# Small levels of a delta rule's inverse: the first product in 64x64 blocks, masked levels laid out wide

## The edit

For the steps after 0, ScalarE cuts out the two 64x64 diagonal blocks in place of four 32x32 ones. GpSimd masks them in two operations: level 0 (`firsts`, 64 wide) and levels 1 to 4 (`later_levels`, 64 wide). The masks are loaded again in this width at the start of the stage. The first product of levels 1 to 4 is one product per 64x64 block. VectorE adds the two halves of level 0 together first. The wide levels do not fit beside the other small tiles, so they lie where `oacc`, the turned keys and values, or a slot of the ring are free; z is therefore loaded back only after level 4 of step 4.

```diff
@@ -1035,8 +1035,17 @@
                 out.append(a.rearrange("p (a b c) -> p a b c", a=shape[0], b=shape[1]) if len(shape) == 3 else a.rearrange("p (a b) -> p a b", a=shape[0]))
             return out
 
-        masks = [small_masks[:, d, :, :] for d in range(2)]
-        ALs, ACs = two_small(LS, HEADS, SM), two_small(HEADS, SM)
+        masks = two_small(LS, 1, 2 * SM)
+        firsts, ACs = two_small(HEADS, 2 * SM), two_small(HEADS, 2 * SM)
+
+        def later_levels(s, d):
+            if s <= NTC:
+                a = oacc[:, 2 * d:2 * d + 2, :]
+            elif s < LAST:
+                a = (kT, vT)[d][:, 0:NTC, :]
+            else:
+                a = m.ring[:, 0, 2 * d * W4:(2 * d + 2) * W4].rearrange("p (c f) -> p c f", c=2)
+            return a.rearrange("p c f -> p (c f)").rearrange("p (a b c) -> p a b c", a=LS - 1, b=HEADS)
         Uc, Vc = ([two_small(HEADS, SM) for _ in range(2)] for _ in range(2))
         Vq, Qs = two_small(HEADS, 2 * SM), two_small(HEADS, 2 * SM)
         ident, own_half = two_small(HEADS, SM)
@@ -1053,6 +1062,7 @@
         (turned, copied, past_done, past_scaled, vb_made, vb_ready, vn_done, vn_ready, sm_done, out_done, state_ready, state_order, first_kept) = sem(
             "kv_turned", "kv_copied", "past_done", "past_scaled", "vb_made", "vb_ready", "vn_done", "vn_ready", "state_sum_done", "out_done", "state_ready", "state_order", "first_kept")
         gb_here = sem(*[f"gate_rows_here{i}" for i in range(4)])
+        masks_here = sem("wide_masks_here")
         z_here, y_here, z_ready, o_added, o_squared, o_rooted, o_inverse, inner_scaled, inner_ready, outer_scaled, outer_ready, y_turned, y_copied = sem(
             "z_here", "y_here", "z_ready", "o_added", "o_squared", "o_rooted", "o_inverse", "inner_scaled", "inner_ready", "outer_scaled", "outer_ready", "gdn_turned", "gdn_copied")
         inner_tiles, outer_tiles = (1, 2), (NT - 1, 0)
@@ -1066,7 +1076,6 @@
         kept_block = lambda i: heads3(m.ring[:, 0, :][:, i * W4:(i + 1) * W4])
         KK = lambda c: kept_block(c - NTC) if c >= NTC else front["kept"][c]
         kw = lambda s, d: AD[s % 2][d] if s else front["key_weights"][d]
-        levels = lambda s, d: ALs[d] if s else front["levels"][d]
         QM = lambda s, d: masked_queries[d] if s in FRESH else kept_block(NT + 2 * (s - NT) + d)
         later = lambda s: LAST + NTC - s
         flat = lambda a: a[:, :, :].rearrange("p h f -> p (h f)")
@@ -1101,12 +1110,12 @@
                         src = S["gates"].rearrange("r t -> (r t)")[r * P:(r + HEADS) * P]
                         sp.dma_start(flat(gb[s % 2][d]), src.partition_broadcast(P)).then_inc(gb_here[2 * (s % 2) + d], 16)
 
+                for d, first in enumerate(("lower0", "upper0")):
+                    at = len(CONST_NAMES) + SEG_NAMES.index(first)
+                    for i in range(2):
+                        sp.dma_start(masks[d][quad(i), :, 0, :], m.const_dram[quad(i), at:at + LS, quad(i)]).then_inc(masks_here, 16)
                 for s in range(1, 4):
                     gate_rows(s)
-                sp.wait_ge(prepared, 2 * NTC)
-                for t in range(NT):
-                    sp.wait_ge(m.z_parked[t], 16)
-                    sp.dma_start(z(t), S["z"][:, t, :]).then_inc(z_here, 16)
                 gate_rows(4)
                 for d in range(2):
                     sp.wait_ge(q_done, step(0, NL, d) + 1)
@@ -1114,6 +1123,10 @@
                 sp.wait_ge(m.mod_stored, 16)
                 m.load_until(sp, m.out1[1] + 1)
                 gate_rows(5)
+                for d in range(2):
+                    sp.wait_ge(q_done, step(LAST - 1, LS - 1, d) + 1)
+                for t in range(NT):
+                    sp.dma_start(z(t), S["z"][:, t, :]).then_inc(z_here, 16)
                 sp.wait_ge(prepared, 2 * CHUNKS)
                 sp.dma_start(cols[:, 0:HEADS, :], S["y"]).then_inc(y_here, 16)
                 sp.wait_ge(y_here, 16)
@@ -1170,8 +1183,18 @@
                     pool.wait_ge(cut_out, 2 * (s - 1) + d + 1)
                     if s > 1:
                         pool.wait_ge(q_done, step(s - 1, LS - 1, d) + 1)
-                    pool.tensor_tensor(ALs[d], ACs[d].unsqueeze(1).to_broadcast([P, LS, HEADS, SM]),
-                                       masks[d].unsqueeze(2).to_broadcast([P, LS, HEADS, SM]), ALU.mult).then_inc(al_ready, 1)
+                    if s == 1 and d == 0:
+                        pool.wait_ge(masks_here, 64)
+                        for t in range(NT):
+                            pool.wait_ge(m.z_parked[t], 16)
+                    if s == NTC + 1:
+                        pool.wait_ge(prepared, 2 * NTC)
+                        pool.wait_ge(vb_made, 2 * NTC)
+                    if s == LAST:
+                        pool.wait_ge(kept_weighed, kept_at(LAST, 1))
+                    pool.tensor_tensor(firsts[d], ACs[d], masks[d][:, 0, :, :].to_broadcast([P, HEADS, 2 * SM]), ALU.mult)
+                    pool.tensor_tensor(later_levels(s, d), ACs[d].unsqueeze(1).to_broadcast([P, LS - 1, HEADS, 2 * SM]),
+                                       masks[d][:, 1:, :, :].to_broadcast([P, LS - 1, HEADS, 2 * SM]), ALU.mult).then_inc(al_ready, 1)
 
                 def queries(s):
 
@@ -1255,9 +1278,12 @@
                         pe.wait_ge(far_spread, 2 * s + d + 1)
                     out = small_bank(d, 0, SM if L <= LS else 2 * SM)
                     for h in range(HEADS):
-                        if L < LS:
+                        if L < LS and s:
+                            for a in (quad(0), quad(1)):
+                                mm = pe.matmul(out[a, h, :], later_levels(s, d)[a, L - 1, h, :], Uc[s % 2][d][a, h, :], start=True, stop=True)
+                        elif L < LS:
                             for b in range(P // SM):
-                                mm = pe.matmul(out[blk(b), h, :], levels(s, d)[blk(b), L, h, :], Uc[s % 2][d][blk(b), h, :], start=True, stop=True)
+                                mm = pe.matmul(out[blk(b), h, :], front["levels"][d][blk(b), L, h, :], Uc[s % 2][d][blk(b), h, :], start=True, stop=True)
                         elif L == LS:
                             for p in range(2):
                                 a, b = row_of(d, p), col_of(d, p)
@@ -1481,8 +1507,8 @@
                     wait_key_weights(act, s, d)
                     if s > 1:
                         act.wait_ge(al_ready, 2 * (s - 2) + d + 1)
-                    for b in range(P // SM):
-                        ins = act.activation(ACs[d][blk(b), :, :], AD[s % 2][d][blk(b), :, blk(b)], ACT.Copy)
+                    for a in (quad(0), quad(1)):
+                        ins = act.activation(ACs[d][a, :, :], AD[s % 2][d][a, :, a], ACT.Copy)
                     ins.then_inc(cut_out, 1)
 
                 def scale_past(s, d):
@@ -1595,7 +1621,9 @@
                     if s >= 2:
                         dve.wait_ge(half_spread, 2 * (s - 2) + d + 1)
                         dve.wait_ge(rest_spread, 2 * (s - 2) + d + 1)
-                    inv.then(dve.tensor_tensor(Vc[s % 2][d], ident, levels(s, d)[:, 0, :, :], ALU.subtract))
+                    if s:
+                        inv.then(dve.tensor_tensor(Uc[s % 2][d], firsts[d][:, :, 0:SM], firsts[d][:, :, SM:], ALU.add))
+                    inv.then(dve.tensor_tensor(Vc[s % 2][d], ident, Uc[s % 2][d] if s else front["levels"][d][:, 0, :, :], ALU.subtract))
                     dve.transpose(Uc[s % 2][d].rearrange("p h f -> p (h f)"), Vc[s % 2][d].rearrange("p h f -> p (h f)")).then_inc(first_ready, 1)
 
                 def next_level(s, L, d):
```

## What the kernel has to compute

```python
a_mat = jnp.where(strict, jnp.einsum("nbhid,nbhjd->nbhij", kb, kc) * decay, 0.0)
eye = jnp.eye(C, dtype=jnp.float32)
t_inv = lax.linalg.triangular_solve(eye + a_mat, jnp.broadcast_to(eye, a_mat.shape),
                                    left_side=True, lower=True, unit_diagonal=True)
u = t_inv @ (vc * bc[..., None])
w = t_inv @ (kb * jnp.exp(gcum)[..., None])
```

## Where the time went without the edit

| what | value |
|---|---|
| median of 3 runs | 2669.92 us (2668.04 to 2674.45) |
| profiled execution, its own time | 2669.59 us |
| its span in the trace | 2667.8 us |
| PE busy | 2508.5 us (94%) |
| DVE / ACT / POOL busy | 919.3 / 662.5 / 248.7 us |
| granted TensorE clock, mean | 0.978 |

### Its profile

The page is one execution under the profiler, slowest core; times in us unless marked ns, Lnnn a source line. Parts: engine busy times, 40 slices in busy tenths (PEclk is TensorE's granted clock), DMA queues, the critical chain, the costliest instruction groups (busy, mean ns, idle before and its releaser), DMA issues. The chain is left out here.

```text
span 2667.8 us, 40911 instructions
## 1 busy us (share of the span) xinstructions
PE 2508.5 (94%) x16808; PEld 1266.1 (47%) x16808; DVE 919.3 (34%) x2052; ACT 662.5 (25%) x1377; POOL 248.7 (9%) x241
## 2 busy tenths in 40 slices
PE   7999899899999999999999989998998999999997
PEld 3554686433433334445544444443357654434443
DVE  2657354412211121567553100013526572210004
ACT  4423884410110011333211111112334221111111
POOL 0100364200000000000100000001004110000001
PEclk9999899999999999999999999999998999999999
DMA  8315304899999983101489999996005159999997
GB/s 319 122 41 187 117 11 153 363 386 429 427 430 430 429 332 139 32 0 64 197 342 399 428 428 428 428 423 239 24 1 199 50 225 387 428 427 429 427 429 288
DMA packets 118013, 736.40 MB, mean 276 GB/s; under 512 B 29127, under 2 KB 32483, under 8 KB 78288
## 3 DMA queue, kind: packets, MB, share of 16 engines
q1 hardware_dynamic: 106656, 703.78, 64.6%
q0 software_dynamic: 7488, 29.10, 2.7%
q10 hardware_dynamic: 3696, 1.06, 0.2%
HBM read 708.11 MB, written 32.55 MB: 278 GB/s over the span
## 5 line engine op out<-in xcount | busy, mean ns | idle before, releaser
L2695 PE MATMUL bank<-ring,expert_in 128*64 128x512 f32 (+1 forms) x1840 | 445.3, 613 | 36.4 <-DMA ring<-in_moe_w_up_dram 17.3
L2695 PEld LDWEIGHTS bank<-ring,expert_in 128*64 128x64 f32 (+1 forms) x1840 | 140.3, 132 | 266.9 <-issue 266.7
L2713 PE MATMUL bank<-ring,hidden_T 128*64 128x512 f32 (+1 forms) x896 | 228.5, 597 | 4.7 <-ACT hidden_T L2571 2.7
L2422 DVE TENSOR_TENSOR hidden<-silu_gate,bank 128x512 f32<-128x512 f32 x32 | 33.8, 1056 | 550.9 <-PE bank L2695 450.8
L1989 PE MATMUL bank<-ring,expert_in 128*64 128x512 f32 x768 | 169.8, 598 | 4.8 <-DMA ring<-in_w_gate_dram 4.8
L2666 PE MATMUL bank<-onehot,x_part 128*128 128x128 bf16 x2880 | 170.5, 219 | 0.0
L2666 PEld LDWEIGHTS bank<-onehot,x_part 128*128 128x128 bf16 x2880 | 163.4, 98 | 1.9 <-issue 1.6
L2695 PE MATMUL bank<-home,expert_in 128*64 128x512 f32 (+1 forms) x320 | 114.1, 599 | 13.0 <-DMA ring<-in_moe_w_up_dram 11.2
L2713 PEld LDWEIGHTS bank<-ring,hidden_T 128*64 128x64 f32 (+1 forms) x896 | 67.6, 129 | 105.5 <-issue 99.8
L686 PE MATMUL bank<-home,ring 128*128 128x512 f32 (+1 forms) x320 | 111.7, 508 | 1.8 <-PEq L216 1.8
L3750 PE MATMUL bank<-x_cols,ring 128*128 128x512 f32 x256 | 111.5, 593 | 1.3 <-PEq L216 1.3
(11 more groups left out here) (720 smaller groups left out, 3951.7 us busy)
## 6 DMA issues: line engine op xcount, KB each, us to landing
ring<-in_moe_w_gate_dram SPq DMA_DIRECT2D x48, 2048.0 KB, 24.4
ring<-in_moe_w_down_dram SPq DMA_DIRECT2D x44, 2048.0 KB, 27.9
ring<-in_moe_w_up_dram SPq DMA_DIRECT2D x42, 2048.0 KB, 27.4
ring<-in_w_gate_dram SPq DMA_DIRECT2D x24, 2048.0 KB, 23.0
ring<-in_w_up_dram SPq DMA_DIRECT2D x24, 2048.0 KB, 20.9
ring<-in_w_down_dram SPq DMA_DIRECT2D x24, 2048.0 KB, 26.4
ring<-in_w_mod_dram SPq DMA_DIRECT2D x12, 2048.0 KB, 10.8
home<-in_moe_w_gate_dram SPq DMA_DIRECT2D x8, 2048.0 KB, 18.3
```

The source lines that it names most:

```text
L2695: mm = pe.matmul(B[2 + 2 * part][rows, :], xe[:, c, rows], ws[e](c), start=(c == 0), stop=(c == NC - 1))
L2713: mm = pe.matmul(B[6 + b][rows, :], hT[:, c, rows], ws[e](c)[:, b * COLS:(b + 1) * COLS], start=(c == 0), stop=(c == NF - 1))
```

## A guess before measuring

TensorE's in-order stream was taken to set the pace where the change acts: 2669.9 us plus 7.2 for slower first products, 1 for mask loads, minus 1 for shorter cuts, plus 0.3 for longer masks, about 2677 us, range 2671 to 2682.

## Measured

Change in run time: +0.41%.

| | before | after |
|---|---|---|
| median | 2669.82 us (20 runs, 2665.25 to 2674.45) | 2676.12 us (20 runs, 2669.42 to 2725.88) |
| ratio, 95% interval | | 1.0041 [1.0026, 1.0056] |
| executions above 2683 us | 0 of 20 | 9 of 20 |
| profiled execution, own time / span | 2669.59 / 2667.8 us | 2704.87 / 2702.7 us |
| mean granted clock in it | 0.978 | 0.964 |

What follows compares the result with a forecast made beforehand.

Steps and rivals of the forecast that it cites:

- The price of the product: First product of each small level on TensorE: 1.05 us instead of 0.69, so 0.36 us more per level.
- The sum: Whole kernel: 2669.9 + 7.2 + 1 - 1 + 0.3, about 2677 us.
- strongest rival: Steps 0 and 2: fuller TensorE products keep the clock at 1.00, giving 2669 us; no chance of its own stated.
- The start: Step 0: four mask loads ahead of the gate rows cost about 1 us, and ScalarE's cuts give about as much back.
- shorter cuts: ScalarE cuts two 64x256 pieces instead of four 32x128, about 0.5 us less each; about 1 us back at the start.
- What was off the path: ScalarE's cuts, GpSimd's masking (1.54 to about 3.1 us per direction) and VectorE's added 0.3 us operation mostly fit in slack.
- longer masks: GpSimd's longer masking beside VectorE: 0.3 us added to the total.

## Afterwards

### Why the prediction was right in its number and missed a cause

The main cause of the slowdown: the first product of a small level is slower on TensorE in 64x64 blocks than in 32x32 blocks, and TensorE sets the pace there; with the 32x32 blocks put back alone, the ratio to the kernel before fell from 1.0041 [1.0026, 1.0056] to 1.0007 [0.9995, 1.0020]. On top, with these products in chunk steps 1 and 2 a low TensorE clock lasts on in some executions, for 100 us in the one traced. The median rose by 6.3 us, from 2669.82 to 2676.12 us. 7 us were forecast, 2677 us in a range of 2671 to 2682 us. By the ratio the change is slower by over 0.3%, which had a chance of 0.38 against 0.55 for within 0.3%.

**The price of the product was right.** It was taken from the second product, which has the same form (32 instructions, 64x64 blocks, 32 columns) and took 1.05 us, where the 64 small ones took 0.69 us. The new product takes 1.05 us, a level at full clock went from 3.91 to 4.28 us, and step 4 from 23.12 to 24.60 us. With the 32x32 blocks put back alone, all else as in the change, a level took 3.91 us. The Trainium skill ("TensorEngine Tiling (Array Packing)", Key Properties) says that tiles operate independently and that different tiles can load weights and multiply in parallel. The trace agrees: a small product, which takes 0.19 us by itself, is issued every 11 ns (0.69 us by 64), with four diagonal blocks to share the array, and a wide one, of 0.22 us, every 33 ns (1.05 us by 32), with two.

**The sum was not what the median is made of.** The sum charged 7.2 us, 0.36 for each of twenty levels, and left the clock as it was before. A short execution of the changed kernel (2668.12 us) shows the slower levels and gives much back. The last section of the stage starts 4.6 us later in it than before (431.7 against 427.1 us). Step 1 begins 2.1 us later. Step 1 is then 2.8 us shorter in spite of its slower products (25.48 against 28.32 us), since before the change the clock fell again there, from about 320 to 331 us, and here it stays at 1.00. Steps 2 to 4 cost 1.1, 1.2 and 1.5 us, and step 5 to the end of the stage another 1.5 us. The prediction's strongest rival was that fuller products keep the clock up, and in short executions a part of it happens. (The window whose clock of 0.88 the prediction read as step 2's opens at 324.00 us, in step 1, which ends at 328.12: the dip is step 1's.) The traces show a nearer reason than fuller products: just ahead of the dip TensorE waited 1.95 us before the change and 1.66 and 1.63 us in two altered kernels with small products in steps 1 and 2, all with the dip; with wide products it waited 0.98 and 0.81 us, and there was none. With the mask loads alone the wait there was 1.20 us, without a dip, and the clock fell near 329 us, behind a wait of 1.50 us. No run varied this wait alone, so that it is the cause is not shown. The eleven short executions have a median of 2672.73 us, 2.9 above before. That the median of all twenty lands 0.9 us from the forecast is luck: the nine long ones lift it by about what the clock gave back.

**What was missed is the other side of the clock.** The prediction treated the clock only as something that could improve. In 9 of 20 executions the time was above 2683 us, up to 2725.88 us, where before, in 20 executions, none was above 2675. In the profiled one (2704.87 us) the clock stood at 1.2 GHz from 281 to 383 us, a level took 7.71 us, and the end of the stage came 41 us late. These executions pull the median up from the short ones. They come with the wide products of steps 1 and 2: with wide products only there, 2 of 10 executions were above 2685 us and the other eight between 2662.6 and 2671.0 us; with wide products only in steps 3 to 5, none of ten was above 2679.6 us and the ratio was 1.0018 [1.0009, 1.0028]. Over all kernels timed, 15 of 41 executions with wide products in steps 1 and 2 were above 2683 us, and none of 30 of the three altered kernels without them. The fall itself is not theirs: in both traces of long executions the clock was low before the first wide product began (from 281 us against 306.9, and from 298 us against 306.3), while in the traces of short ones it was back by 291 to 297 us. What goes with the wide products is that a clock which was low when they began stayed low, for 33 us of step 1 in one trace and 76 us in the other. Small products too began at the low clock, at the start of step 2 (328.1 us before the change, 330.1 us with wide products in steps 3 to 5 alone), and there it was full again within 3 us. The kernel before was timed 44 more times beside the altered ones: 42 executions lay between 2664.2 and 2677.6 us, and two took 4413.95 and 4332.26 us at mean granted clocks of 0.605 and 0.555. Nothing here explains those two, and they are not the tail meant above.

**The start: wrong by 2 us, and not the cause of the tail.** The prediction charged about 1 us for the mask loads ahead of the gate rows and took as much back for shorter cuts, so nothing in all. ScalarE waited 1.4 to 1.5 us for the rows, a cut of one direction fell from 1.25 to 0.82 us, and TensorE waited 3.2 us where it had waited 0.8; step 1 began 2.1 us late. The wait looked like the reason for the fall of the clock near 281 us and for the tail, but neither needs it: with the gate rows fetched first TensorE's longest wait in step 0 was 0.83 us, step 1 still began 1.9 us late, the clock fell at the same place, and 4 of 10 executions were above 2685 us. And the wait does not bring the tail alone: with the 32x32 products put back it was still 2.91 us, and none of ten was above 2678.8 us. The late start goes with the low clock in step 0, which lasted about 3 us before and 10 and 16 us in these traces; how much of the 2 us is the clock's was not separated.

**What was off the path stayed there.** GpSimd's masking went from 1.54 to 3.08 us per direction, as estimated. In step 4 the masks of the second direction were done at 435.26 us, 0.3 us behind the start of VectorE's first use, but that use is of the first direction's; the second direction's came at 436.01 us, with no wait. Behind it VectorE still waited for TensorE (0.46 us). So the 0.3 us that the sum added for longer masks did not appear: step 4 grew by 1.48 us, which is its four levels. The first line is GpSimd in the changed kernel, second direction, the others VectorE:

```profile
432.90 2.36 POOL L1196 TENSOR_TENSOR ring<-ring 128x1024 f32<-128x1024 f32 x1
```

```profile
435.00 0.41 DVE L1625 TENSOR_TENSOR ring<-ring 128x128 f32<-128x128 f32 x1
...
436.01 0.25 DVE L1625 TENSOR_TENSOR ring<-ring 128x128 f32<-128x128 f32 x1
...
437.39 0.88 DVE L1646 TENSOR_SCALAR inv_T<-bank 64x256 f32<-64x256 f32 x2 [0.46 <-PE bank L1314]
```

**What stays open.** Why the clock falls near 281 us in each trace with the mask loads, and near 290 us before, was not found; one trace for each kernel, and two of the changed one, do not say how often it does. Shorter pauses of TensorE remain a candidate for it. Nor was it shown what of the wide products keeps it low: their blocks, their number, or that TensorE's stream is longer.

### What to carry to other kernels

Price a change of a product's shape by the same shape elsewhere in the trace, per group and not per instruction: half as many instructions took 1.5 times as long; that only two blocks share the array in place of four fits this, though block size and their number were not varied apart. Where a stretch lives near a change of the clock, look at the spread of many executions and not at one trace or the median alone, and try the change in single stretches: here the same product costs a little in steps 3 to 5 and goes with both a gain and a long tail in steps 1 and 2.

### What the runs showed of the hardware

- The low clock can last while TensorE is busy all the time. In the window from 298 to 340 us of the kernel with wide products in steps 1 and 2, TensorE is busy for 42.00 of 42.00 us at a granted clock of 0.51, and in the changed kernel from 290 to about 383 us. The Trainium skill ("TensorE: Matmul & The Clock Gate", What's actually happening) says that "the default state is throttled, and activity releases the throttle". The trace agrees with the two levels (0.50 and 1.00), and shows beside it that 42 us and more than 90 us of unbroken work passed at the lower one; here the measurement decides.
- Both long stretches of low clock ended within 2 us of the 32x32 products of a level 5 (337.1 and 381.3 us). The level 5 of step 1 in the changed kernel, at 337.7 us, did not end it, so this is a coincidence of two traces and not a rule.
- The same page (Why this matters for your kernels) advises against idle gaps between bursts of products, as they bring the clock back down. Here a gap of 3.2 us cut to 0.83 us left the fall of the clock at the same place, 281 us; so that gap is not needed for it. Gaps as such are not ruled out: in that trace too TensorE was busy for only 6.80 us of the 10 before 280 us.
- At the lower level of the clock a level of the inverse took 7.71 us on TensorE against 4.28 us at the upper one, 1.8 times as long and not twice.
